# A float32 decoder block on eight cores: split float32r products replaced by unsplit float32 products

**Trace summary.** How to read it: one execution, slowest core, us unless ns; L and a number is a source line. 1 busy time by engine, 2 the same in 40 slices (tenths; PEclk the granted TensorE clock), 3 DMA queues, 4 the chain that set the end, 5 groups by cost and what they waited for, 6 DMA issues and landing times.

```text
span 272.8 us, 2750 instructions; the slowest of 8 cores (265.3 to 272.8 us)
## 1 busy us (share of the span) xinstructions
PE 219.2 (80%) x934; PEld 168.6 (62%) x934; DVE 208.9 (77%) x233; ACT 190.6 (70%) x241; POOL 14.1 (5%) x15
## 2 busy tenths in 40 slices
PE   1498887676999599999689876877999967799780
PEld 1376654465787478867468654666777746578660
DVE  1566777647875777888796879989999788886883
ACT  3575866566563757577794868997888686787742
POOL 1000000000004000000006200210000000000000
PEclk9999999886899889999999999799999999979886
DMA  5999999999999999999999998799999999999801
GB/s 66 300 286 256 275 325 309 344 332 347 318 291 371 335 328 344 341 346 341 344 346 305 279 394 309 264 310 300 325 345 364 329 357 342 285 297 300 262 32 38
DMA packets 20781, 81.72 MB, mean 299 GB/s; under 512 B 2464, under 2 KB 2720, under 8 KB 13600
## 3 DMA queue, kind: packets, MB, share of 16 engines
q1 hardware_dynamic: 20768, 81.55, 92.4%
HBM read 81.28 MB, written 0.26 MB: 299 GB/s over the span
## 4 chain that ended last, share of the span: by engine, by line
issue 34%; DMA 32%; DVE 15%; SPq 8%; ACT 6%; PE 3%; POOL 1%; POOLq 0%; ACTq 0%; DVEq 0%
DMA w_raw<-in_stream 32%; DVE w_lo L655 11%; SPq L274 8%; ACT w_hi L474 4%; DVE xt L658 1%; PE ps L310 1%; PE ps L312 1%; PE ps L311 1%; POOL r L866 1%; DVE square L658 1%; DVE x_own L658 1%; ACT L498 0%; ACT xt L474 0%; ACT x_own L474 0%; DVE v_gelu L652 0%
## 5 line engine op out<-in xcount | busy, mean ns | idle before, releaser
L655 DVE TENSOR_TENSOR w_lo<-w_raw,w_hi 128x512 fp32r<-128x512 f32 (+1 forms) x136 | 179.3, 1348 | 42.2 <-ACT w_hi L474 41.5
L474 ACT ACTIVATE w_hi<-w_raw 128x512 fp32r<-128x512 f32 (+1 forms) x136 | 155.0, 1160 | 55.4 <-DMA w_raw<-in_stream 53.2
L310 PE MATMUL ps<-w_hi,xt 128*128 128x512 f32 x104 | 45.0, 433 | 12.4 <-DVE w_lo L655 10.9
L311 PE MATMUL ps<-w_lo,xt 128*128 128x512 f32 x104 | 43.3, 416 | 0.0
L312 PE MATMUL ps<-w_hi,xt 128*128 128x512 f32 x104 | 43.2, 415 | 0.0
L317 PE MATMUL ps<-w_hi,xt 128*128 128x512 f32 x88 | 35.9, 408 | 0.4 <-DVE w_lo L655 0.4
L318 PE MATMUL ps<-w_lo,xt 128*128 128x512 f32 x88 | 35.4, 402 | 0.0
L310 PEld LDWEIGHTS ps<-w_hi,xt 128*128 128x128 f32 x104 | 21.1, 203 | 23.0 <-DVE w_lo L655 12.7
L312 PEld LDWEIGHTS ps<-w_hi,xt 128*128 128x128 f32 x104 | 21.1, 203 | 4.9
L310 PE MATMUL ps<-w_hi,ht 128*128 128x512 f32 x44 | 19.4, 440 | 5.3 <-DVE w_lo L655 4.9
L311 PEld LDWEIGHTS ps<-w_lo,xt 128*128 128x128 f32 x104 | 21.2, 204 | 3.8
(11 more groups left out here) (79 smaller groups left out, 165.5 us busy)
## 6 DMA issues: line engine op xcount, KB each, us to landing
w_raw<-in_stream SPq DMA_DIRECT2D x56, 1024.0 KB, 16.3
w_raw<-in_stream SPq DMA_DIRECT2D x80, 256.0 KB, 13.5
x_res<-in_x SPq DMA_DIRECT2D x2, 256.0 KB, 5.4
w_pool<-in_pool SPq DMA_DIRECT2D x1, 256.0 KB, 18.5
w_spatial<-in_spatial SPq DMA_DIRECT2D x1, 256.0 KB, 18.6
gain_bc<-in_gain SPq DMA_DIRECT2D x1, 256.0 KB, 18.2
out_own<-x_own SPq DMA_DIRECT2D x1, 256.0 KB, 2.9
band<-in_band SPq DMA_DIRECT2D x1, 128.0 KB, 18.4
```

Source lines behind the costliest of these rows:

```text
L310: nc.tensor.matmul(ps[:, bank, :], stat[:, HI], hi, start=first, stop=False)
L311: nc.tensor.matmul(ps[:, bank, :], stat[:, HI], lo, start=False, stop=False)
L474: return nc.scalar.activation(dst, src, ACT.Copy, scale=scale)
L655: return nc.vector.tensor_tensor(dst, a, hi.bitcast(F32), ALU.subtract)
```

**Starting point.**

- median of 3 runs: 273.52 us
- span of the profiled execution, slowest core (core 1): 272.8 us
- spans of the 8 cores: 265.3 to 272.8 us
- TensorE / VectorE / ScalarE busy on core 1: 80% / 77% / 70%
- moved by DMA per core: 81.72 MB, 299 GB/s over the span

**Reference program.**

```python
def swiglu(h, w_gate, w_up, w_down):
    return (jax.nn.silu(h @ w_gate) * (h @ w_up)) @ w_down

x = x + 0.5 * swiglu(rmsnorm(x, ffn1_norm), ffn1_w_gate, ffn1_w_up, ffn1_w_down)
p = rmsnorm(x, mix_norm) @ w_in            # 1024 x 1536, cut into u, v, z
y_a = gmlp_mixer(u, v, ...)                # gelu, rmsnorm per head, causal 128x128 per head, u * (W v + b)
y_b = pool_mixer(z, ...)                   # causal means over 2/4/8/16 tokens less z, then 128x128 per group
x = x + concat([y_a, y_b]) @ w_out         # 1024 x 1024
x = x + 0.5 * swiglu(rmsnorm(x, ffn2_norm), ffn2_w_gate, ffn2_w_up, ffn2_w_down)
return rmsnorm(x, final_norm)
```

**Modification.** The weights are no longer split. TensorE gets float32 operands for every product.

- **FFN 1** keeps everything transposed (features on the partitions, 128 tokens along the free side). Each 128x128 block of weights is the **stationary** operand, `xm` or `hidden` with 128 tokens moves: 22 x 16 products for gate and up, 8 x 22 for down. Nothing is turned. The normalisation comes in after the product through `r_wide`, a row spread over the partitions by a product with a diagonal.
- **v** keeps x stationary and moves 512 weight columns; **z** has weights stationary and 80 tokens moving; **u**, the output projection and **FFN 2** have the 64 own tokens stationary, and two products stand **side by side** (`pair`): one writes PSUM partitions 0 to 63, one 64 to 127.
- `w_raw` has **19** buffers, and a buffer is freed by TensorE itself (`w_used`). All grains but the last are loaded whole.
- **x comes in already transposed on ScalarE's DMA queue**, beside the weights on SyncE's. The tables of bias, counts and final gain come as two rows, and are spread by products with K = 2 (`rows_spread`).
- The pooling is done by VectorE in shifted adds, and the output leaves in two halves on two queues.

```diff
-RAW = 7
-PARTS = 6
+RING = 19
-PIECED = set(range(FIRST)) | {AT["gate_up", 1, 0, h] for h in range(2)} | set(range(N_GRAINS - ENDING, N_GRAINS))
+PIECED = {LAST}
...
             def load(n, pieces=range(PIECES)):
-                if n >= RAW:
-
-                    sp.wait_ge(wlo_ready, splits(n - RAW))
+                if n >= RING:
+                    sp.wait_ge(w_used, n - RING + 1)
...
-            def window_product(bank, stat, n, i, first, last):
-
-                hi, lo = parts(n, i)
-                nc.tensor.matmul(ps[:, bank, :], stat[:, HI], hi, start=first, stop=False)
-                nc.tensor.matmul(ps[:, bank, :], stat[:, HI], lo, start=False, stop=False)
-                return nc.tensor.matmul(ps[:, bank, :], stat[:, LO], hi, start=False, stop=last)
...
+            def gate_up(b):
+                g = b // 2
+                if b % 2 == 0 and g >= 2:
+                    pe.wait_ge(hidden_ready, g - 1)
+                n = AT["gate_up", 0, b]
+                for side in range(2):
+                    cut = slice((2 * side + b % 2) * P, (2 * side + b % 2 + 1) * P)
+                    for k in range(KD):
+                        arrived(n, KD * side + k)
+                        if b == 0 and side == 0:
+                            pe.wait_ge(xm_ready, k + 1)
+                        last = nc.tensor.matmul(ps[:, GU_BANK[g % 2], cut], block_of(n, KD * side + k),
+                                                xm[:, k, :], start=k == 0, stop=k == KD - 1)
+                last.then_inc(w_used, 1)
...
+            def pair(bank, stat, n, lo, apart, width, first, last):
+
+                for e, rows in enumerate(HALVES):
+                    made = nc.tensor.matmul(ps[rows, bank, 0:width], stat, span(n, lo + e * apart, width),
+                                            start=first, stop=last)
+                return made
...
+            for g in range(CHUNKS):
+                act.wait_ge(gate_ready, g + 1)
+                if g >= 2:
+                    act.wait_ge(hidden_ready, g - 1)
+                nc.scalar.activation(silu[:, g % 2, :], gate[:, g % 2, :], ACT.Silu).then_inc(silu_ready, 1)
```

More of the change, by code:

```diff
@@ L89, in plan_stream @@
     for f in range(2):
[L90 to L94, removed]
+        order += [("gate_up", f, b) for b in range(FB)]
+        order += [("down", f, i) for i in range(KD * FB // BLOCKS)]
         if f == 0:
@@ new lines, in arrived, with norm_sum @@
+            def arrived(n, i):
+                if n in PIECED:
+                    if i % 4 == 0:
+                        pe.wait_ge(piece_loaded[n, i // 4], 16)
+                elif i == 0:
+                    pe.wait_ge(w_loaded[n % RING],
+                               16 * sum(m % RING == n % RING and m not in PIECED for m in range(n + 1)))
+            def norm_sum(norm, k):
+                pe.wait_ge(squared, KD * norm + k + 1)
+                last = nc.tensor.matmul(ps[:, SUM_BANK, 0:1], square[:, k, :], ones[:, 0:1],
+                                        start=k == 0, stop=k == KD - 1)
+                if k == KD - 1:
+                    last.then_inc(sum_done, 1)
@@ new lines, in down @@
+            def down(j):
+                if j >= 2:
+                    pe.wait_ge(down_read, j - 1)
+                for b in range(FB):
+                    i = j * FB + b
+                    n = AT["down", 0, i // BLOCKS]
+                    arrived(n, i % BLOCKS)
+                    if j == 0 and b % 2 == 0:
+                        pe.wait_ge(hidden_ready, b // 2 + 1)
+                    last = nc.tensor.matmul(ps[:, DOWN_BANK[j % 2], 0:P], block_of(n, i % BLOCKS),
+                                            hidden[:, b, :], start=b == 0, stop=b == FB - 1)
+                    if i % BLOCKS == BLOCKS - 1:
+                        last.then_inc(w_used, 1)
+                    elif b == FB - 1:
+                        last.then_inc(down_done, 1)
@@ new lines, in _ @@
+            for k in range(KD):
+                n, i = AT["v", k // 4], k % 4
+                arrived(n, 4 * i)
+                pe.wait_ge(xm_ready, KD + k + 1)
+                last = nc.tensor.matmul(ps[:, V_BANK, :], xm[:, k, :], span(n, i * BANK, BANK),
+                                        start=k == 0, stop=k == KD - 1)
+                if i == 3:
+                    last.then_inc(w_used, 1)
+                if k == 3:
+                    norm_sum(1, KD - 1)
+            spread(1)
@@ new lines, in _ @@
+            for k in range(KD):
+                n, i = AT["u", k // 4], k % 4
+                arrived(n, 4 * i)
+                last = pair(U_BANK, xm[:, k, OWN:], n, i * BANK, 2 * P, 2 * P, k == 0, k == KD - 1)
+                if i == 3:
+                    last.then_inc(w_used, 1)
+            pe.wait_ge(pool_loaded, 16)
+            pe.wait_ge(diff_ready, 1)
+            for g in range(GROUPS):
+                last = nc.tensor.matmul(ps[:, POOLED_BANK, g * OWN:(g + 1) * OWN], w_pool[:, g * P:(g + 1) * P],
+                                        diff[:, g, :], start=True, stop=True)
@@ new lines, in _ @@
+            last.then_inc(pooled_done, 1)
+            pe.wait_ge(masked, 1)
+            pe.wait_ge(vnorm_ready, 1)
+            for q in range(PAIRS):
+                for e, rows in enumerate(HALVES):
+                    head = 2 * q + e
+                    last = nc.tensor.matmul(
+                        ps[rows, SPATIAL_BANK, q * OWN:(q + 1) * OWN],
+                        v_gelu[:, head * HEAD_DIM:(head + 1) * HEAD_DIM],
+                        w_spatial[:, head * OWN:(head + 1) * OWN], start=True, stop=True)
```

1003 lines of the change are left out of this document (418 added, 585 removed).

**After the run.** Run time went down by 6.9%.

The changed kernel takes 255.11 us (median of 4 runs, 254.27 to 255.53), against 273.89 us for the kernel before (4 runs, 273.42 to 275.17): a ratio of 0.9308, with a 95% interval of 0.9274 to 0.9342. That is 18.8 us less. The forecast was 250.6, the range 245 to 281. In some executions of the changed kernel and its variants (none of these four, but three of five of the same kernel when it ran again beside the experiments: 268.6, 268.7 and 288.2 us) TensorE's clock fell to 0.81 on some cores and they took longer; those are left out of every ratio, and single cores at 0.81 are spoken of only where they tell something.

The account below looks back on a forecast made before the run. The prediction took the DMA stream of 76 grains to bound the kernel: last landing at 243.4 us plus a 6.5 us tail gives a 249.9 us span, and 0.7 more the forecast of 250.6, range 245 to 281.

Parts of the forecast that it names:

- The bound: Whole kernel: the DMA stream of 76 grains sets the time; forecast stream-bound at 245 to 253 us, chance 0.52.
- cover: TensorE in FFN 2: alone it would be ready at 227.5 us, 16 us before the last landing.
- One sign of it: SyncE's weight queue: it would hardly wait for a buffer, with DMA at 335 to 345 GB/s from 10 us on.
- The price of a float32 product: FFN 1 on TensorE: load hides the matmul, 0.224 us a product; the other reading, in turn, gives 0.33.
- Rival 3: FFN 1: loads do not hide, 0.33 us a product, time 291 us; chance 0.08 with anything dearer.
- The last landing: End of the weight stream: 1.4 MB in the first 10 us, the rest at 340 GB/s, last piece in at 243.4 us.
- The tail: From last landing to end: last pair, normalisation, DMA out and hand-overs, 6.5 us.
- the step from span to time: After the sum: the runs' median lies 0.7 us over the span.
- the likeliest case alone: Whole kernel: the range the likeliest case would have on its own, 247 to 253 us.
- In before the first grain: Start: x on ScalarE's queue lands before the first grain; TensorE starts FFN 1 at about 11 us.
- Rival 4: DMA stream: the change opens nothing, rate stays at 299 to 310 GB/s, time 264 us or more; chance 0.05.
- Rivals 1 and 2: TensorE's clock: falls early and stays, about 280 us, chance 0.17; or falls for part, 253 to 272, chance 0.14.

Follow-up runs that it names:

- e5: Changed kernel with three products of eight done twice in gate and up of FFN 1; no ratio, cores at full clock span 266.0 to 268.7 us.
- e8: Changed kernel with x and gain columns issued on SyncE's queue ahead of the weights instead of on ScalarE's; 256.46 us, ratio 0.9373.
- e3: Changed kernel with every second product of gate and up in FFN 1 left out; 255.39 us, ratio 0.9339.
- e6: Kernel before with whole grains at the start, only grain 0 and the last six in pieces; 267.58 us, ratio 0.9715.
- e9: Kernel before with VectorE's split cut to one column per instruction and low weight parts left out of the products; 273.24 us, ratio 0.9935.
- e7: Kernel before with 9 raw buffers and 5 of each part instead of 7 and 6; 273.59 us, ratio 0.9954.
- a_after: Changed kernel run again unaltered beside the later experiments; ratio 0.9345 from 255.5 and 255.7 us, other three executions 268.6, 268.7 and 288.2 us.
- e4: Changed kernel with one product of eight done twice in gate and up of FFN 1; no ratio, cores at full clock span 251.3 to 252.7 us.
- e1: Changed kernel with 7 weight buffers instead of 19; ratio 1.0024, profiled execution 274.78 us.
- e10: Changed kernel with 18 buffers loaded two grains at a time, 16 KB per partition; no ratio, last landings at 241.9 to 245.5 us on cores not at 0.81.

**Why the prediction came out as it did.**

**The bound was right.** The stream bounds both kernels, TensorE stays within the ring, catches up in FFN 2 (222 us) and has cover: 16 us forecast, 14 to 15 by e5. One sign of it did not come: SyncE was to wait hardly ever for a buffer, and it waits 113 us in 49 waits for TensorE to free one, most of it here:

```profile
SPq L228 <- PE ps L305: 40.5, 19, 5.8
SPq L228 <- PE ps L295: 29.4, 11, 3.5
```

When FFN 1 ends, 43 grains are in and 33 used: ten lie ready, and the other nine buffers are in flight. The ring is full, and the stream still isn't held: the loads in flight keep the DMA engines busy, at 337 GB/s.

**The price of a float32 product was right.** Of the two readings of the earlier trace rows the first holds: 92 matmuls in 10 us without a gap are 0.109 us each, the same as the turns, and loads and matmuls are equally many.

```profile
30.00:40.00 10.00, 10.00 (x92) 10.00 (x91) 0.85 (x2) 0.42 (x1) 0.00 (x0) 1.00 0.99 338
```

Rival 3 (0.33 us a product, 291 us) has fallen. In FFN 2, twelve pairs of 512 columns take 5.37 us:

```profile
175.11 5.37 PE L305 MATMUL ps<-w_raw,xm 128*64 128x512 f32 x24 [0.79 <-DVE xm L522]
```

Less the last one's drain, a pair starts every 0.43 us, both halves together; two in turn would take 0.87. So side by side holds at 512 columns too. The row is also the first of gate and up in FFN 2.

**Three terms of the sum were mis-sized.** The last landing was put at 243.4 and came at 246.6. The first 10 us carried 187 GB/s, which alone would have helped by 1.4 us; against it stand 339 instead of 340 GB/s from 10 to 240 us (0.7), 81.0 MB to load instead of 80.8 (0.6), and above all the end, which the sum took at the full rate: from 240 to 246.6 us only 189 GB/s arrive, which loses some 3. The tail was put at 6.5 and took 5.9: each half of the output lands in 1.8 or 1.9 us, where the sum had 2.9 for the whole. And the step from span to time was put at 0.7 us, as for the profiled execution of before against the median; here it is 1.8 (254.27 against 252.5; 1.7 to 1.8 in the four runs). Together + 3.2 - 0.6 + 1.1 = + 3.7, and the median over the profiled execution adds the last 0.8: 255.1, two us above the 247 to 253 of the likeliest case alone. For before, its own execution of 274.27 us would have given 1.5 us for that step: a time has to be set against the span of its own execution.

**"In before the first grain" was wrong, and cost nothing.** x was to be in ahead of the first grain "since both share the engines". The first grain landed at 9.1, x at 9.9 and 17.0 us, and between its halves, at 13.7, the 16 KB of gain columns, for which the first product had to wait:

```profile
13.69 0.87 DVE L531 TENSOR_SCALAR xm<-x_win,cols 128x128 f32<-128x128 f32 x4 [13.69 <-DMA cols<-in_columns]
```

Sharing works against x: its loads go beside the megabytes of the other queue, and on core 0 of e8, ahead of them, they land at 3.5 to 5.9 us. The Trainium skill, "DMA: Bandwidth & Descriptors", section "Queues, rings and completion order", says that each DMA engine goes round the queues that have work, a packet at a time; the landings agree. TensorE began at 14.1 instead of 11 and waited 1.2 us for the second half of x, ran at half pace for its first 7 us, which loses 3, and again for 3.4 us later, which loses 1.7 (both below). These 9 us are why FFN 1 ended at 143.7 instead of 134.8. The mixer took 31.4 us, 1.4 less than its 32.8, so the first product of FFN 2 came at 175.1 instead of 167.6. e8 and e3 show that none of it is on the path.

**The source of the gain was put in the wrong proportion.** The prediction named pieces as one of three things that lengthen the stream, and spoke of the split at length. By e6 thirteen pieced grains are worth 7.8 us, the largest single part. The shorter tail is 5.6 us by the two profiles. What is left of the 18.8, some 5 us, fits the mixer and FFN 2 going at 337 and 342 instead of 325 and 321 GB/s (e6), of which the 321 are the pieces at the end once more. Of the mixer's share, by e9 the work of VectorE's split is worth 1.8 us, and by e7 two more buffers 1.3. The tail and the rest were only read from profiles; no kernel tried the parts together, and whether the tail's 5.6 and the rest simply add up stays open.

**Rival 4** (the change opens nothing, 299 to 310 GB/s) fell: 337 to 342. **Rivals 1 and 2** did not come true in the four runs of the result, and did in three of the five of a_after (268.6 and 268.7 us, and 288.2, which is above the range). That the forecast time came out is in this respect luck of the executions. The rule of the Trainium skill, "TensorE: Matmul & The Clock Gate", Part 1, a die at 13/16 once three of its cores run dense matmuls, would have made it 280; all eight cores ran loads and matmuls back to back for 125 us and averaged 0.989 to 0.998. Where the clock did fall, it took two cores of each die and left two (e4), or it came early to two cores of one die alone (268.7 us in a_after), or, in one execution of e1, all four of one die (0.83 to 0.84) and none of the other. The trace agrees with the rule's level, not with its condition. Putting 0.17 on rival 1 was not too much: in e5 the fall came at 28 us, and cost 27.

**What to carry to other kernels.**

Before moving work onto an engine, ask what it can be laid beside: a stage that is slower than the stream (3.6 us a grain against 3.1) is free if a ring is deep enough to bank the difference and a later stage is fast enough (1.8 us) to pay it back; size the ring for that sum plus the loads in flight, and test it by shortening it. Read GB/s, not only the busy share, for each stretch: DMA engines at 1.00 carried 292 GB/s on core 1 when the loads were cut into 2 KB a partition, and 344 when they were whole. A long wait of the issuing queue for a consumer, or a chain that names an engine for most of the span, does not say that this engine bounds: removing its work does. And cover that is spent on dearer products is gone when the clock falls: on a pair of cores at 0.82 to 0.89 the changed kernel spanned 14 to 34 us more, where the kernel before lost nothing.

**What the runs showed of the hardware that was not expected.**

- **Half pace at the start, which the clock column doesn't show.** The first products of the changed kernel on core 6, and the pace just after the clock's records begin, at 21.6 us:

```profile
17.33:21.33 4.00, 4.00 (x18) 4.00 (x19) 0.53 (x3) 0.34 (x1) 0.00 (x0) 1.00 0.95 307
22.00:26.00 4.00, 4.00 (x38) 4.00 (x38) 0.45 (x2) 0.00 (x0) 1.13 (x3) 1.00 1.02 348
```

  4 / 18 = 0.222 us a matmul, twice the 0.109 of later: the lower of the two levels, 1.2 GHz, though the column says 1.00. TensorE had done nothing before 14.1 us. The count of instructions is the safer clock.
- **A clock of 0.50 in the middle of gapless work.** On core 6, TensorE fell to half for 3.4 us, with matmuls before, in and after. Its timeline there:

```profile
104.20 1.98 PE L361 MATMUL ps<-pair_row 2*128 2x512 f32 x4
106.11 6.81 PE L295 MATMUL ps<-hidden,w_raw 128*128 128x128 f32 x44
```

and the window of the fall:

```profile
107.00:110.40 3.40, 3.40 (x18) 3.40 (x17) 0.00 (x0) 0.00 (x0) 0.00 (x0) 0.50 0.98 330
```

  Five of the eight cores show it, each 0.7 to 2.0 us after the start of the last matmul of line 361, in which only 2 of the 128 rows work. In e4, e5 and e10, where that line comes later (112 or 152 us), the stretch, where it occurs, moves with it, to 115 or 155 us. So tables spread by products with K = 2 seem to have a price beyond their own 2 us. That they cause it was not tried.
- **0.81 comes to pairs of neighbouring cores**, (0, 1), (2, 3), (4, 5) or (6, 7), within 0.5 us of each other, often between 177 and 188 us, soon after FFN 2 begins, and it can end while the work goes on (e5, at 187 us). In the kernel before it came at 141 us to cores 2 and 3. What sets it off was not found.
- **Pieces of 2 KB a partition hurt some cores more than others**: 288 to 292 GB/s on cores 1, 2, 4 and 6, 320 to 330 on 0, 3, 5 and 7 in the kernel before, from 10 to 50 us. In e7 the slow ones are 0, 3, 5 and 7 (291 to 294): one of each pair of neighbours, and not always the same. With whole grains all eight stand at 344 to 348 (e6), or 336 to 342 (the changed kernel).
